# A streaming encoder layer on 8 cores: every second pair of weight chunks issued from GpSimd's queue

## The chip, the cores and the metric

One Trainium2 chip, all 8 cores, one launch of one program. Each core computes the layer for its own tokens (32 of the 256 prompt tokens, and on two of the cores 16 of the 32 sample tokens) and streams the whole set of weights from DRAM, some 125 MB. The cores exchange nothing. The metric is the device time in microseconds of the slowest core.

## The reference

Everything is float32. The layer has a sparse attention branch (A), a low-rank latent attention branch (B) and merge gates:

```python
xn = rmsnorm(h, norm_g)
aq, ak, av, agate, iq, ik, iw, cq, ckv, kr, bgate, mg = split_proj(xn @ w_in)   # 9872 columns
o_a = dsa_attend(...)                        # indexer, top-k keys, softmax
y_a = (o_a * jax.nn.silu(agate)) @ w_o_a
o_b = mla_attend(...)                        # w_uq, w_uk, w_uv, softmax
y_b = (o_b * jax.nn.silu(bgate)) @ w_o_b
g = jax.nn.sigmoid(mg)
m = g[..., :D_MODEL] * y_a + g[..., D_MODEL:] * y_b
h = h + m @ w_out
y = rmsnorm(h, final_g)
```

There is one layer, D_MODEL is 2048, 256 prompt tokens and 32 sample tokens behind 256 cached ones. The outputs are y and the new keys, values and latents.

## The kernel before

The program is written engine by engine: each engine has its own list of instructions, and they wait for each other through semaphores.

The weights are packed ahead of the launch into `rows`, one row for each of the 128 partitions, as 122 chunks in the order in which TensorE uses them (`ORDER`). A chunk is 2048 floats in a row (8 KB, 1,024 KB over the partitions); the last eight, `wlast`, are 512 floats. The names follow the matrices: `kv`, `iq`, `aq`, `cq`, `ag`, `bg` are parts of the input projection; `uq`, `uk`, `uv` the low-rank matrices; `mg0` to `mg3` the four groups of merge gates, eight chunks each; `wo` the two branch outputs; `wout` and `wlast` the last projection. The late part of the order is: `bg` (chunks 37 to 44), `uq`, `mg0` (48 to 55), `uk` (56, 57), `mg1` (58 to 65), `mg2` 0 to 3 (66 to 69), `uv` (70, 71), `mg2` 4 to 7 (72 to 75), `mg3` (76 to 83), `wo` (84 to 99), `wout` (100 to 113), `wlast` (114 to 121).

In SBUF there is a ring of ten chunks (`RING`, `ring`); chunk i lives in slot i % 10. `LOADS` groups the chunks into transfers: from chunk 4 to chunk 107 two neighbouring chunks are one transfer of 2,048 KB (16 KB to each partition), the others go alone. There are 70 transfers, named here by the number of their first chunk. SyncE issues all of them, in order (L312). Before the load of chunks i and i + 1 it waits until `chunk_used` has reached i + 2 - 10, that is until TensorE has used the chunks that lay in those slots. A load that has landed adds 16 to the semaphore of its first slot, `landed[i % RING]`; `landing_counts` works out for each chunk which semaphore and which count TensorE must wait for, and `taken` does the waiting.

TensorE's list, written out by hand, sets the order of the work: the main matmuls (`main`, L387) of a group of the projection, and between chunks of these the small pieces of the two attentions. The stretch that matters here is: `uk` (L584); `mg1` chunks 0 and 1; the branch A output (L592, L596); `mg1` 2 and 3; transposes (L417); `mg1` 4 and 5; the latent scores (L613 to L623); `mg1` 6 and 7; `mg2` 0 and 1; the latent output (L635, L641); `mg2` 2 and 3; `uv` (L652); and the rest of `mg2` and `mg3`. Then come `wo` (L687), `wout` (L709) and `wlast` (L717). After each chunk TensorE adds one to `chunk_used` (two after both chunks of `uv`).

GpSimd does little: memsets and copies at the start; then a wait for the first `mg0` chunk and three memsets (L356 to L358); then it waits for the end of the last projection and does one multiplication (L363). ScalarE issues a few small transfers of its own and one of 216 KB, the new keys and values (L890, 128 rows of 1,728 bytes).

Of the kernel before, what the change touches and what calls it, by code (L numbers as in the profile page):

```python
# [64 lines left out]
SLOT = 2048  # L65
RING = 10
# [4 lines left out]
def chunk_order():  # L71

    def some(name, first, end):
        return [(name, c) for c in range(first, end)]

    early = [("kv", 0, 1), ("iq", 0, 1), ("kv", 1, 2), ("iq", 1, 3), ("kv", 2, 3), ("iq", 3, 6), ("kv", 3, 4), ("iq", 6, 8),
             ("aq", 0, 1), ("kv", 4, 5), ("aq", 1, 4), ("kv", 5, 6), ("aq", 4, 7), ("kv", 6, 7), ("aq", 7, 8), ("cq", 0, 3),
             ("kv", 7, 8), ("cq", 3, 4), ("ag", 0, 3), ("kv", 8, 9), ("ag", 3, 8)]
    late = [("bg", 0, 8), ("uq", 0, 3), ("mg0", 0, 8), ("uk", 0, 2), ("mg1", 0, 8), ("mg2", 0, 4), ("uv", 0, 2), ("mg2", 4, 8),
            ("mg3", 0, 8), ("wo", 0, 16), ("wout", 0, KD - 2), ("wlast", 0, 8)]  # L80
    return [chunk for part in early + late for chunk in some(*part)]


ORDER = chunk_order()
NUMBER = {chunk: i for i, chunk in enumerate(ORDER)}
# [4 lines left out]
def row_starts():  # L90

    starts, at = {}, 0
    for name, c in ORDER:
        starts[name, c] = at
        at += WIDTHS[name]
    return starts, at


STARTS, ROW_END = row_starts()


def loads():

    made, i = [], 0
    while i < len(ORDER):
        n = 2 if 4 <= i < NUMBER["wout", 8] and i % RING % 2 == 0 and i % RING < RING - 1 else 1
        made.append((i, n))
        i += n
    return made


def landing_counts():

    counts, done = {}, [0] * RING
    for i, n in LOADS:
        done[i % RING] += 1
        for j in range(n):
            counts[i + j] = (i % RING, 16 * done[i % RING])
    return counts


LOADS = loads()
LANDING = landing_counts()


# [17 lines left out]
def hybrid_layer(nc, d):  # L143
    ctx = ExitStack()
    with ctx:
        def sem(name):
            return ctx.enter_context(nc.semaphore(name))
# [64 lines left out]
        ring_cols = ring[:].rearrange("p s n -> p (s n)")  # L212
# [22 lines left out]

        ps = ctx.enter_context(nc.psum_tensor("ps", [P, 8, 512], F32))

        landed = [sem(f"landed{i}") for i in range(RING)]
        chunk_used = sem("chunk_used")
        group_read = sem("group_read")  # L240
        kv_read = sem("kv_read")
# [42 lines left out]
        def chunk_done(name, c):  # L284

            return NUMBER[name, c] + 1
# [9 lines left out]
        @block.sync  # L296
        def _(sp):

            middle = HEAD + KD // 2 * NTOK
            for part, cols in enumerate((slice(0, middle), slice(middle, HEAD + KD * NTOK))):  # L300
                sp.dma_start(x_in[:, cols], d["rows"][:, X_START + cols.start:X_START + cols.stop]).then_inc(x_all_landed[part], 16)
            for i, n in LOADS:
                if i == 1:
                    sp.dma_start(table[:], d["rows"][:, TABLE_START:TABLE_START + TABLE]).then_inc(table_landed, 16)
                    sp.wait_ge(rope_cleared, 2)
                    sp.dma_start(rope_small[0:IDX_DIM // 4, :, :], d["rope_ik"]).then_inc(rope_landed, 16)
                    sp.dma_start(rope_small[IDX_DIM:IDX_DIM + ROPE // 2, :, :], d["rope_kr"]).then_inc(rope_landed, 16)
                    sp.dma_start(rope_ak[:], d["rope_ak"]).then_inc(rope_landed, 16)
                if i + n > RING:
                    sp.wait_ge(chunk_used, i + n - RING)  # L310
                first, width = STARTS[ORDER[i]], n * WIDTHS[ORDER[i][0]]
                sp.dma_start(ring_cols[:, SLOT * (i % RING):SLOT * (i % RING) + width],  # L312
                             d["rows"][:, first:first + width]).then_inc(landed[i % RING], 16)

            sp.wait_ge(y_ready, 1)
            sp.wait_ge(y_ready_act, 1)
            sp.dma_start(d["y"][0], hg[0:OWN]).then_inc(y_out, 16)
            sp.wait_ge(y_out, 2 * 16)

        @block.gpsimd  # L320
        def _(pool):
            pool.memset(x_own[:, :, OWN:SLOTS], 0.0).then_inc(own_cleared, 1)

            pool.memset(rope_small[0:IDX_DIM, 0, :], 1.0).then_inc(rope_cleared, 1)
            pool.memset(rope_small[0:IDX_DIM, 1, :], 0.0).then_inc(rope_cleared, 1)
            pool.memset(ones[:], 1.0).then_inc(ones_set, 1)
            pool.memset(eps, EPS).then_inc(eps_set, 1)
            pool.memset(picked[:], 0.0).then_inc(pads_cleared, 1)
            pool.memset(made[:, M_GATHER_S + OWN_S:MADE], 0.0).then_inc(pads_cleared, 1)

            def held(rows, first, count, cols):

                return x_all[rows, first:first + count, cols]

            seg, rest = slice(DEC, DEC + SEG), slice(DEC + SEG, OWN_FIRST)
            pool.wait_ge(x_all_landed[0], 16)
            for i in range(2):
                pool.tensor_copy(ckv_past[:, i, :].rearrange("p (k n) -> p k n", n=SEG), held(slice(0, P), 4 * i, 4, seg))\
                    .then_inc(pool_self, 1)
                pool.wait_ge(pool_self, 3 * i + 1)  # L340
                for n, (rows, to) in enumerate(((slice(0, 64), ik2), (slice(64, P), kr2))):
                    pool.tensor_copy(to[rows, P * i:P * i + P].rearrange("p (k n) -> p k n", n=REST),
                                     held(rows, 4 * i, 4, rest)).then_inc(pool_self, 1)
                    pool.wait_ge(pool_self, 3 * i + 2 + n)
                pool.sem_inc(past_taken, 1)
            pool.wait_ge(x_all_landed[1], 16)
            pool.tensor_copy(v_past[:].rearrange("p t (k n) -> p (t k) n", n=SEG), held(slice(0, P), 8, 4, seg))\
                .then_inc(past_taken, 1)
            for g in range(2):
                last = pool.tensor_copy(ak_t[:, g, 0:PAST].rearrange("p (k n) -> p k n", n=SEG),  # L350
                                        held(slice(0, P), 12 + 2 * g, 2, seg))
            last.then_inc(past_taken, 1)

            pool.wait_ge(ctok_copied, 3)
            pool.wait_ge(chunk_used, chunk_done("mg0", 0))
            pool.memset(o_lat[:], 0.0).then_inc(lat_cleared, 1)  # L356
            pool.memset(qr_s[:], 0.0).then_inc(lat_cleared, 1)
            pool.memset(og_a[:], 0.0).then_inc(lat_cleared, 1)  # L358

            bank, n, g, col = H_PARTS[1]  # L360
            pool.wait_ge(fg_copied, 1)
            pool.wait_ge(middle_copied, 1)
            pool.tensor_tensor(hg[:, g, col:col + n], m_part[:, 0, 0:n], final_g[:, g, col:col + n], ALU.mult)\  # L363
                .then_inc(h_weighted, 1)

        @block.tensor
        def _(pe):
            def taken(name, c, width):

                place, count = LANDING[NUMBER[name, c]]  # L370
                pe.wait_ge(landed[place], count)
# [357 lines left out]
        def _(act):  # L729
            def split_weights(v):  # L730

                place, count = LANDING[NUMBER["kv", v]]
                act.wait_ge(landed[place], count)
# [647 lines left out]
```

## Time and profile before

| | us |
|---|---|
| median of 2 runs | 387.07 |
| the two runs | 386.26, 387.88 |
| profiled execution, device time | 386.38 |
| its span, first to last instruction (core 4, the slowest) | 384.6 |
| spans of all cores | 377.1 to 384.6 |
| TensorE busy, of the span | 330.8 (86%) |
| VectorE, ScalarE, GpSimd busy | 102.2, 68.1, 9.3 |
| moved by DMA | 125.17 MB, mean 325 GB/s |

The profile is of one execution, read on its slowest core unless a core is named. A load's time runs from its issue to its landing, so it holds the time in which it stands behind loads issued before it. TensorE's busy time counts matmuls that overlap. The granted clock is the share of full speed (2.4 GHz) that the chip let TensorE run at.

### The profile page before, as it was taken

The numbers are of one execution on the slowest core, as the hardware profiler recorded it, in microseconds if no ns is written. First come the engines' busy times: TensorE is split into PE (matmuls) and PEld (weight loads), VectorE is DVE, ScalarE is ACT, GpSimd is POOL, SyncE is SP. The second block draws the span as 40 slices with busy tenths as digits, with TensorE's granted clock in tenths as the row PEclk, the third lists the DMA queues.
The fourth block names the chain that finished last, engine by engine and source line by source line (L and its number), as shares of the span: only waits on it lengthen the run. The fifth ranks groups of instructions, "written<-read, shape, count | busy, mean of one in ns | idle before, by whom it ended". The sixth has DMA issues, their size and how long they took to land.

```text
span 384.6 us, 4139 instructions; the slowest of 8 cores (377.1 to 384.6 us)
## 1 busy us (share of the span) xinstructions
PE 330.8 (86%) x1752; PEld 170.6 (44%) x1752; DVE 102.2 (27%) x266; ACT 68.1 (18%) x144; POOL 9.3 (2%) x24
## 2 busy tenths in 40 slices
PE   0299999999499999999999999999995857786874
PEld 0277677647384743333334464663331212242432
DVE  1989943230304595002300111004000010100003
ACT  2772202220305022212111112001010000000002
POOL 2300000000000000002000000000000000000000
PEclk9999999999988888888888888887899898998998
DMA  7999999999999979999999999949999999999992
GB/s 213 316 336 348 343 343 341 343 343 343 349 346 343 344 282 304 340 339 339 356 344 341 351 348 351 346 167 305 329 343 344 344 348 346 351 346 342 344 342 77
DMA packets 10938, 125.17 MB, mean 325 GB/s; under 512 B 1268, under 2 KB 1398, under 8 KB 2728
## 3 DMA queue, kind: packets, MB, share of 16 engines
q1 hardware_dynamic: 10704, 124.48, 94.7%
q10 hardware_dynamic: 216, 0.43, 0.3%
q8 instruction: 14, 0.23, 0.2%
q14 instruction: 4, 0.03, 0.0%
HBM read 124.29 MB, written 0.61 MB: 325 GB/s over the span
## 4 chain that ended last, share of the span: by engine, by line
PE 63%; DMA 31%; DVE 3%; ACT 1%; issue 1%; SPq 0%; ACTq 0%
DMA ring<-in_rows 31%; PE ps L387 30%; PE ps L407 4%; PE ps L408 4%; PE ps L409 4%; PE ps L417 3%; PE ps L687 2%; PE ps L709 2%; PE ps L528 2%; DVE w_lo L948 1%; PE ps L641 1%; PE ps L615 1%; PE ps L635 1%; PE ps L652 1%; PE ps L584 1%; DVE x_in L984 1%
## 5 line engine op out<-in xcount | busy, mean ns | idle before, releaser
L387 PE MATMUL ps<-ring,x_own 128*64 128x512 f32 (+1 forms) x576 | 143.3, 641 | 1.2 <-DMA ring<-in_rows 1.2
L387 PEld LDWEIGHTS ps<-ring,x_own 128*64 128x64 f32 x576 | 41.6, 148 | 75.8 <-issue 71.1
L407 PE MATMUL ps<-x_hi,w_hi 128*128 128x256 f32 x144 | 43.5, 302 | 17.2 <-DVE w_lo L948 17.2
L408 PE MATMUL ps<-x_lo,w_hi 128*128 128x256 f32 x144 | 42.4, 294 | 0.0
L409 PE MATMUL ps<-x_hi,w_lo 128*128 128x256 f32 x144 | 42.3, 294 | 0.0
L407 PEld LDWEIGHTS ps<-x_hi,w_hi 128*128 128x128 f32 x144 | 29.5, 205 | 21.9 <-DVE w_lo L948 17.4
L709 PE MATMUL ps<-ring,m_t 128*64 128x512 f32 (+1 forms) x168 | 27.7, 476 | 11.2 <-DMA ring<-in_rows 11.2
L408 PEld LDWEIGHTS ps<-x_lo,w_hi 128*128 128x128 f32 x144 | 29.4, 204 | 0.0
L409 PEld LDWEIGHTS ps<-x_hi,w_lo 128*128 128x128 f32 x144 | 29.4, 204 | 0.0
L948 DVE TENSOR_TENSOR w_lo<-ring,w_hi 128x512 fp32r<-128x512 f32 x36 | 22.5, 686 | 25.1 <-ACT w_hi L738 25.0
L738 ACT CAST w_hi<-ring 128x512 fp32r<-128x512 f32 x36 | 19.6, 617 | 50.8 <-DMA ring<-in_rows 46.5
L709 PEld LDWEIGHTS ps<-ring,m_t 128*64 128x64 f32 x168 | 12.1, 144 | 26.6 <-issue 12.6
L687 PE MATMUL ps<-ring,og_b_t 128*64 128x512 f32 x64 | 17.9, 709 | 6.3 <-DMA ring<-in_rows 6.3
L687 PE MATMUL ps<-ring,og_a 128*64 128x512 f32 x64 | 14.6, 596 | 6.5 <-DMA ring<-in_rows 6.5
L1215 DVE SCALAR_TENSOR_TENSOR m_part<-mg,ps 128x512 f32<-128x512 f32 x4 | 2.7, 687 | 64.7 <-PE ps L687 54.1
L687 PEld LDWEIGHTS ps<-ring,og_b_t 128*64 128x64 f32 x64 | 5.3, 161 | 18.2 <-issue 12.6
L1225 DVE COPY m_part<-ps 128x256 f32<-128x256 f32 x1 | 0.4, 425 | 43.6 <-PE ps L717 43.6
L687 PEld LDWEIGHTS ps<-ring,og_a 128*64 128x64 f32 x64 | 4.5, 136 | 16.3 <-issue 10.2
L897 ACT ACTIVATE m_t<-ps 128x512 f32<-128x512 f32 x2 | 1.2, 597 | 53.7 <-PE ps L417 53.7
L1158 DVE TENSOR_REDUCE soft<-ps 128x1 f32<-128x256 f32 (+1 forms) x6 | 2.6, 436 | 23.2 <-PE ps L618 10.4
L770 ACT ACTIVATE mg<-ps,stat 128x512 f32<-128x512 f32 x4 | 2.7, 687 | 29.0 <-PE ps L387 29.0
L743 ACT ACTIVATE x_hi<-x_in 128x256 fp32r<-128x256 f32 x16 | 6.6, 494 | 6.7 <-DMA x_in<-in_rows 6.7
(298 smaller groups left out, 269.6 us busy)
## 6 DMA issues: line engine op xcount, KB each, us to landing
ring<-in_rows SPq DMA_DIRECT2D x52, 2048.0 KB, 21.3
ring<-in_rows SPq DMA_DIRECT2D x10, 1024.0 KB, 25.1
ring<-in_rows SPq DMA_DIRECT2D x8, 256.0 KB, 14.9
x_in<-in_rows SPq DMA_DIRECT2D x1, 1040.0 KB, 7.3
x_in<-in_rows SPq DMA_DIRECT2D x1, 1024.0 KB, 10.8
table<-in_rows SPq DMA_DIRECT2D x1, 360.0 KB, 15.0
out_new_kv<-own_kv ACTq DMA_DIRECT2D x1, 216.0 KB, 12.8
out_y<-hg ACTq DMA_DIRECT2D x1, 192.0 KB, 2.6
```

Of the source, the lines that this page charges most:

```text
L387: last = nc.tensor.matmul(ps[64 * half:64 * half + 64, n % 2, 0:cols.stop - cols.start], x_own[:, k, :], w[:, i, cols], start=k == 0, stop ...
L407: nc.tensor.matmul(out, w_hi[:, k, :], x_hi[:, k, :], start=k == 0, stop=False)
L408: nc.tensor.matmul(out, w_hi[:, k, :], x_lo[:, k, :], start=False, stop=False)
L409: last = nc.tensor.matmul(out, lo[:, k, :], x_hi[:, k, :], start=False, stop=k == KD - 1)
L417: last = nc.tensor.transpose(ps[0:b.shape[1], bank, col:col + n], b, ident[0:n, 0:n])
L528: last = nc.tensor.matmul(ps[64 * half:64 * half + 64, 4, :], cq_t[:, k, :], w[:, k, :], start=k == 0, stop=k == KL - 1)
L584: last = nc.tensor.matmul(ps[64 * half:64 * half + 64, QABS_BANKS[2 * c + i], :], qn_t[:, 2 * c + i, half, :], w[:, 2 * i + half, :], star ...
L687: last = nc.tensor.matmul(ps[64 * half:64 * half + 64, Y_BANKS[group][b], :], og[:, k % 4, k // 4, :], w[:, i, 512 * half:512 * half + 512 ...
L709: last = nc.tensor.matmul(ps[64 * half:64 * half + 64, bank, 0:n], m_t[:, k // 8, k % 4, k // 4 % 2, :], w[:, 2 * g + half, col:col + n], ...
L738: nc.scalar.copy(hi, ring[:, place, cols]).then_inc(w_hi_done, 1)
L743: nc.scalar.activation(x_hi[:, k, :], x_all[:, k, :], ACT.Copy, scale=first_g[:, k:k + 1])\
L948: nc.vector.tensor_tensor(w_lo[:, place, cols], ring[:, place, cols], hi.bitcast(F32), ALU.subtract)\
```

## The change

From chunk 58 (the first of `mg1`) on, the two-chunk loads whose first chunk is a multiple of four are taken off SyncE's list and put on GpSimd's: 60, 64, 68, 72, 76, 80, 84, 88, 92, 96, 100 and 104, 12 loads and 24 x 1,024 KB of the stream. SyncE issues the pairs between them and everything from chunk 106 on. GpSimd's list gets them behind its three memsets and ahead of its last multiplication. Each waits for the same count of `chunk_used` as before. The loads of the two queues have semaphores of their own, so that a count belongs to one queue.

```diff
-    counts, done = {}, [0] * RING
+    counts, done = {}, [0] * (2 * RING)
     for i, n in LOADS:
-        done[i % RING] += 1
+        place = i % RING + (RING if (i, n) in POOL_LOADS else 0)
+        done[place] += 1
         for j in range(n):
-            counts[i + j] = (i % RING, 16 * done[i % RING])
+            counts[i + j] = (place, 16 * done[place])
...
+POOL_LOADS = [load for load in LOADS if load[1] == 2 and load[0] >= NUMBER["mg1", 0] and load[0] % 4 == 0]
...
-        landed = [sem(f"landed{i}") for i in range(RING)]
+        landed = [sem(f"landed{i}") for i in range(2 * RING)]
...
             for i, n in LOADS:
+                if (i, n) in POOL_LOADS:
+                    continue
...
+            for i, n in POOL_LOADS:
+                pool.wait_ge(chunk_used, i + n - RING)
+                first = STARTS[ORDER[i]]
+                pool.dma_start(ring_cols[:, SLOT * (i % RING):SLOT * (i % RING + n)],
+                               d["rows"][:, first:first + n * SLOT]).then_inc(landed[RING + i % RING], 16)
```

## Rows read from the trace of the kernel before

**Rows 1.** The page, chain that ended last, shares by engine.

```profile
PE 63%; DMA 31%; DVE 3%; ACT 1%; issue 1%; SPq 0%; ACTq 0%
```

**Rows 2.** The cores: span and mean granted clock.

```profile
core 0: 378.1 us, clock 0.967
...
core 2: 383.6 us, clock 0.889
...
core 4: 384.6 us, clock 0.896
```

**Rows 3.** Windows, core 4: length, PE PEld DVE ACT POOL busy, clock, DMA share, GB/s.

```profile
185.00:250.00 65.00, 65.00 (x261) 31.79 (x260) 9.13 (x38) 10.80 (x34) 0.00 (x0) 0.81 0.99 347
...
250.00:260.00 10.00, 10.00 (x90) 6.66 (x91) 0.69 (x1) 0.00 (x0) 0.00 (x0) 0.81 0.46 177
...
300.00:340.00 40.00, 29.82 (x154) 11.22 (x150) 3.44 (x5) 0.60 (x1) 0.00 (x0) 0.93 0.99 348
```

**Rows 4.** Windows, core 2, one stretch, same columns.

```profile
250.00:260.00 10.00, 10.00 (x66) 4.35 (x64) 4.49 (x21) 1.67 (x3) 0.00 (x0) 1.00 1.00 346
```

**Rows 5.** Waits of SyncE's queue: us in total, times, longest.

```profile
SPq L312 <- PE ps L387: 196.9, 32, 17.3
```

**Rows 6.** Timeline of TensorE, core 4: start, length, line, tiles, count.

```profile
199.27 4.38 PE L584 MATMUL ps<-ring,qn_t 128*64 128x512 f32 x16
203.48 4.38 PE L387 MATMUL ps<-ring,x_own 128*64 128x512 f32 x16
...
211.05 4.43 PE L387 MATMUL ps<-ring,x_own 128*64 128x512 f32 x16
```

**Rows 7.** Timeline of SyncE, core 4: issues of loads 56, 58, 60, 64, 76, 78.

```profile
175.71 0.33 SPq L312 DMA_DIRECT2D ring<-in_rows  x1
...
180.76 0.33 SPq L312 DMA_DIRECT2D ring<-in_rows  x1
...
185.55 0.33 SPq L312 DMA_DIRECT2D ring<-in_rows  x1
...
199.49 0.33 SPq L312 DMA_DIRECT2D ring<-in_rows  x1
...
242.49 0.33 SPq L312 DMA_DIRECT2D ring<-in_rows  x1
...
255.96 0.33 SPq L312 DMA_DIRECT2D ring<-in_rows  x1
```

**Rows 8.** DMA issues, core 4, loads 56, 58, 60, 76, 78: size, us to landing.

```profile
ring<-in_rows SPq DMA_DIRECT2D x1, 2048.0 KB, 18.1
...
ring<-in_rows SPq DMA_DIRECT2D x1, 2048.0 KB, 19.2
...
ring<-in_rows SPq DMA_DIRECT2D x1, 2048.0 KB, 21.9
...
ring<-in_rows SPq DMA_DIRECT2D x1, 2048.0 KB, 11.6
...
ring<-in_rows SPq DMA_DIRECT2D x1, 2048.0 KB, 9.6
```

**Rows 9.** Timeline, core 0: a load of SyncE and the transfer of ScalarE.

```profile
250.70 0.33 SPq L312 DMA_DIRECT2D ring<-in_rows  x1
...
253.20 0.38 ACTq L890 DMA_DIRECT2D out_new_kv<-own_kv  x1
```

**Rows 10.** DMA issues, core 0, the same two: size, us to landing.

```profile
ring<-in_rows SPq DMA_DIRECT2D x1, 2048.0 KB, 22.2
...
out_new_kv<-own_kv ACTq DMA_DIRECT2D x1, 216.0 KB, 11.8
```

**Rows 11.** Windows, core 0, before and during ScalarE's transfer.

```profile
240.00:257.00 17.00, 17.00 (x124) 8.13 (x124) 5.18 (x22) 1.88 (x4) 0.00 (x0) 1.00 1.01 345
257.00:264.40 7.40, 6.61 (x32) 2.01 (x28) 0.00 (x0) 0.48 (x1) 0.00 (x0) 1.00 1.00 340
```

**Rows 12.** Windows, core 4, behind a wait of TensorE for the ring.

```profile
298.90:302.30 3.40, 3.40 (x10) 1.19 (x9) 0.00 (x0) 0.00 (x0) 0.00 (x0) 0.50 1.03 357
```

## The prediction

> **What bounds the kernel now.** I read the chain first: 63% of it is TensorE, 31% the weight stream from DRAM, and the two alternate, so neither share says where a change counts [rows 1]. Next the cores, since the time is that of the slowest: core 4 needs 384.6 us at a mean granted clock of 0.896, core 0 only 378.1 us at 0.967 [rows 2]. The profiled run took 386.38 us, so 1.8 us lie around core 4's span.
>
> The windows show which limit holds where on core 4. From 185 to 250 us both are full: TensorE 65.00 us of 65 at a granted clock of 0.81, DMA 347 GB/s. From 250 to 260 TensorE is still full, but the DMA engines drop to a share of 0.46 and 177 GB/s: the ring is full of chunks that TensorE has not used. From 300 on it is the reverse: DMA share 0.99, TensorE 29.8 us of 40 [rows 3]. Core 2, at clock 1.00, has no such hole: 346 GB/s from 250 to 260 [rows 4]. So on core 4 the end is set thus: TensorE is late until about 256, the stream stands still for it, and what is left of the stream runs at its rate to the end. A microsecond that TensorE loses before 256 is a microsecond of the total.
>
> Last, SyncE's own waits: 196.9 us of them, in 32 waits, end on a main matmul [rows 5]. SyncE has time to spare; issuing is no limit, and taking 12 issues off it is worth nothing by itself.
>
> **What is removed and added.** SyncE loses 12 issues of 2,048 KB (chunks 60, 64, 68, ... 100, 104), 0.33 us each [rows 7], 4.0 us in all, hidden behind its waits. GpSimd gets 12 waits and 12 issues. Nothing on its queue is held up: ahead stand three memsets behind the first mg0 chunk, behind it only the multiplication for the last normalisation, which waits until the end of the projection, long after chunk 104 is asked for. Neither queue holds up the other: each load still waits for the same count of used chunks. Bytes, destinations and matmuls stay. GpSimd's own price for an issue stands in no row; SyncE's is 0.33 us, and ten times that still lies within the delay that I allow below, so it gets no term of its own.
>
> **What is moved: the order of arrival.** This part costs. Today one queue serves the loads in order. At 347 GB/s a load of 2,048 KB takes 2.097 MB / 347 GB/s = 6.0 us. The loads of chunks 56, 58 and 60 are asked for at 175.71, 180.76 and 185.55 [rows 7] and land 18.1, 19.2 and 21.9 us later [rows 8]: at 193.8, 200.0 and 207.4. TensorE takes them up at 199.3, 203.5 and 211.1 [rows 6], so each is 3.5 to 5.5 us early. That is all the slack there is.
>
> How a second queue shares the 16 engines can be read from the one big transfer that ScalarE issues. On core 0 it is asked for at 253.20, after a load of 2,048 KB at 250.70 [rows 9]. The load lands 22.2 us after its issue (272.9), the later transfer 11.8 us (265.0) [rows 10]. So it did not stand behind SyncE's backlog. It is 128 rows, 8 for each engine; if they take turns with SyncE's rows of 16 KB (at 347/16 = 21.7 GB/s 0.76 us, its own 1.7 KB 0.08 us), 8 turns are 6.7 us, and 5.1 us remain for the way from the issue to the first turn and from the last turn to the landing. I take turns row by row, and 4 us to the first turn; the ends are 0 and 5.1.
>
> The Trainium skill (DMA: Bandwidth & Descriptors, section Queues, rings and completion order) says that an engine goes round its queues and drains a whole packet, several descriptors, before it switches. The overtaking agrees with the going round; no run here shows how large a packet of GpSimd's is. With all 8 rows of a load in one turn, GpSimd's load would be through sooner, and SyncE's would lose the same 6.0 us to it.
>
> Now the walk on core 4, each queue at half rate while both have work. Chunk 60, now GpSimd's, is asked for at 185.6 and starts at 189.6. SyncE's load 56 has 193.8 - 189.6 = 4.2 us left, takes 8.4 and lands at 198.0, still before 199.3. Load 60 has 1.8 us left and is done at 201.6; SyncE's load 58 has then had 1.8 of its 6.0. Load 64 (GpSimd) is asked for at 199.49 [rows 7] and starts at 203.5; 58, alone until then, has 2.3 left, takes 4.6 and lands at 208.1. TensorE wants it at 203.5: **a stall of 4.6 us**, while half the stream goes to load 64, whose chunks come two pairs of chunks and the attention scores later. With no delay to the first turn the same walk puts 58 at 211.8, a stall of 8.3; with 5.1 us at 207.0, one of 3.5.
>
> There is no cover: TensorE has no idle time to give from 185 to 250, so the stall moves back everything up to load 78, which waits for mg2's chunk 3 and is asked for at 255.96. The load ahead of it, asked for at 242.49, landed 11.6 us later, at 254.1 [rows 7, 8]. The hole in the stream that begins there grows by the stall.
>
> To this a part for the clock. Where TensorE waited for the stream, 298.9 to 302.3 ran at a granted 0.50 (1.2 GHz) [rows 12]. Such a piece after the new stall loses 3.4 x (1 - 0.50/0.81) = 1.3 us; I count it once. The lower end is nothing.
>
> After 286 the pairs land in another order, GpSimd's early and SyncE's late, but the ring holds five loads, the stream has work throughout, and after chunk 104 all loads are SyncE's again. I put this at nothing. If the stream ran empty there, a time would cost what the first load after the hole takes over 6.0: 9.6 us for load 78 [rows 8], 3.6 us.
>
> **The sum**, against the profiled run: 386.38 + 4.6 + 1.3 = 392.3 us. The median of the two runs, 387.07, lies 0.7 above it, which makes 393.0. Bounds of this case: 386.4 + 3.5 and 386.4 + 8.3 + 1.3, 390 to 396.
>
> **Rivals.**
> - *Nothing is lost.* The same bytes go through the same engines. If GpSimd's rows wait behind SyncE's backlog, or the slowest core of a run is one with core 2's clock and no hole in its stream, the time stays at 385 to 389. Against it: core 0's overtaking transfer, and core 4 is the slowest. The Trainium skill (DMA: Bandwidth & Descriptors, section Issuing engines are not separate DMA queues) says that issuing from several engines saves the issue time alone; by that rule the time is this one, 387.
> - *GpSimd's queue is the slow one.* If its turn is a quarter of SyncE's, load 60 gets a fifth of the stream while SyncE has work. From 189.6 SyncE has 4.2 + 6.0 + 6.0 + 6.0 us of loads, which at four fifths last 28 us, to 217.4; load 60, wanted at 211.1, lands at about 218. A stall of 6.9 us, and perhaps a second one of the kind in a later pair: with the clock 386.4 + 8.2 to 386.4 + 15.1, 395 to 402. With each GpSimd load a tenth dearer instead: 12 x 0.6 = 7.2 us more, 394, or 400 on top of the stall. Nothing in the profile speaks for it or against it, as GpSimd issues no transfer now. The Trainium skill (the same page, section SWDGE vs HWDGE vs iDMA) names packets of preferably at most 4,096 B on GpSimd's path, a quarter of a row here; no run here shows it.
> - *Faster: two queues fill the stream better.* For it: a window of 3.4 us on core 4 reached 357 GB/s [rows 12]. Against it: the DMA share is 0.99 already [rows 3], and while two queues ran side by side on core 0 the rate was 340 GB/s, against 345 just before [rows 11]. From 186 to 375 at 357 in place of 347 would give 189 x (1 - 347/357) = 5.3 us, 382; two per cent, 7.7 us, begin at 347 / (1 - 7.7/189) = 362 GB/s.
>
> **Chances.** Overtaking with a stall 0.48 (two thirds of it under 394.8), nothing lost 0.18, GpSimd slow 0.22, faster 0.12 (0.09 of it under 379.3). About 2% is what a measurement of this kernel tells from no change: 379.3 to 394.8 around the median. Faster 0.09; within 2% 0.32 + 0.18 + 0.03 = 0.53; slower 0.16 + 0.22 = 0.38. The range from 385 to 403 leaves out the gain (0.12) and the far end of the slow queue (some 0.08); the likeliest case's own range is 390 to 396.
>
> **What would show it.** Right: on core 4 TensorE waits for the ring shortly after 203, where it did not before; load 60 lands some 6 us earlier and 58 some 8 us later; the hole after 254 is longer by the stall; the rate elsewhere stays near 347 GB/s. Wrong: 58 still lands near 200; or 60 itself comes after 211 (a slow GpSimd queue); or the rate with both queues is clearly above 347; or the slowest core is one whose stream has no hole.

## The result, and the profile after

| | before | changed |
|---|---|---|
| median, us | 387.03 (10 runs) | 394.45 (11 runs) |
| lowest to highest | 386.22 to 389.17 | 391.47 to 397.76 |
| ratio | | 1.015, 95% interval 1.0114 to 1.0187 |
| profiled execution, us | 386.38 | 397.38 |
| its span, core 4 | 384.6 | 395.3 |

The change made the kernel slower by 1.1 to 1.9%, less than the 2% that the forecast took a measurement to tell from no change. The ratio on the median before is 392.8 us; 393 was forecast. The ratio leaves out the longest runs; the medians of all lie 7.4 us or 1.9% apart, and the profiled execution is one of the longer ones, so that part of its 11 us is not the change's. The decomposition below separates the two.

The page of the changed kernel: its head, the two queues of the stream, and the issues (engine, count, size, median us to landing):

```profile
span 395.3 us, 4139 instructions; the slowest of 8 cores (380.9 to 395.3 us)
...
q1 hardware_dynamic: 8976, 99.32, 73.8%
q0 software_dynamic: 1728, 25.17, 18.2%
...
ring<-in_rows SPq DMA_DIRECT2D x40, 2048.0 KB, 16.5
ring<-in_rows POOLq DMA_DIRECT2D x12, 2048.0 KB, 17.6
```

GpSimd's 12 loads make 1,728 packets, 144 a load: the 128 rows of 16 KB and 16 small ones. Its packets are rows, just as SyncE's are. While loads of both queues are under way on core 4, from 195 to 200 us, the two move equally many (queue, packets, MB, share of the packets' time):

```profile
q0 software_dynamic: 58, 0.95, 54.1%
q1 hardware_dynamic: 56, 0.82, 45.8%
```

So they do take turns. The first row of load 60 starts at 194.89, 4.45 us after the issue below, and the last at 206.72, 11.8 us later, about twice the 6.0 us that a load takes alone.

Now the walk of the prediction, with the issues of loads 56, 58, 60, 64 and 78 on core 4 (SyncE's and GpSimd's timelines; these answer to [rows 7]):

```profile
180.32 0.33 SPq L316 DMA_DIRECT2D ring<-in_rows  x1
...
185.38 0.33 SPq L316 DMA_DIRECT2D ring<-in_rows  x1
...
190.44 0.72 POOL L367 DMA_DIRECT2D ring<-in_rows  x1 [5.49 <-PE ps L397]
...
204.39 0.54 POOL L367 DMA_DIRECT2D ring<-in_rows  x1 [13.23 <-PE ps L397]
...
266.72 0.33 SPq L316 DMA_DIRECT2D ring<-in_rows  x1
```

and the landings of 56, 58, 60 and 78 (the DMA issues, for [rows 8]):

```profile
ring<-in_rows SPq DMA_DIRECT2D x1, 2048.0 KB, 21.6
...
ring<-in_rows SPq DMA_DIRECT2D x1, 2048.0 KB, 26.8
...
ring<-in_rows POOLq DMA_DIRECT2D x1, 2048.0 KB, 18.0
...
ring<-in_rows SPq DMA_DIRECT2D x1, 2048.0 KB, 9.0
```

From issue to landing load 56 takes 3.5 us longer than before, 58 takes 7.6 longer (26.8 for 19.2), and 60, issued last of the three, 3.9 less (18.0 for 21.9). Load 60 is in at 208.4, load 58 only at 212.2. TensorE meets exactly that (its timeline, for [rows 6]; in brackets the idle time ahead and what ended it):

```profile
203.89 4.38 PE L594 MATMUL ps<-ring,qn_t 128*64 128x512 f32 x16
212.20 6.40 PE L397 MATMUL ps<-ring,x_own 128*64 128x512 f32 x16 [3.93 <-DMA ring<-in_rows]
...
221.81 4.43 PE L397 MATMUL ps<-ring,x_own 128*64 128x512 f32 x16
```

A wait of 3.93 us stands where there was none, and the 16 matmuls behind it take 6.40 us, against 4.38 for the same ones before. The windows of core 4 show why, and what follows (same columns as [rows 3]):

```profile
30.00:110.00 80.00, 80.00 (x480) 53.45 (x479) 33.49 (x84) 15.20 (x29) 0.00 (x0) 0.81 1.00 344
...
210.50:217.40 6.90, 5.20 (x14) 1.50 (x16) 0.00 (x0) 0.00 (x0) 0.00 (x0) 0.50 0.97 351
245.00:250.00 5.00, 5.00 (x25) 1.95 (x23) 0.46 (x3) 1.67 (x4) 0.00 (x0) 0.81 0.08 33
256.00:270.00 14.00, 14.00 (x101) 9.74 (x101) 1.57 (x5) 0.39 (x3) 0.00 (x0) 0.81 0.47 171
300.00:340.00 40.00, 27.89 (x106) 9.54 (x108) 2.75 (x4) 1.57 (x3) 1.59 (x3) 0.88 1.00 345
```

From 210.5 to 217.4 the granted clock is 0.50, the 1.2 GHz level. TensorE, later by all this, leaves the ring full: from 245 to 250 the stream moves 33 GB/s, a hole that did not exist, and the old hole follows (171 GB/s). From 300 on the rate is 345 GB/s, against 348 before.

**Where the time went.** Load 78's issue cuts the run into three parts. Until load 56 is asked for, core 4 needs 180.32 us, 4.6 more than before; no load of GpSimd's has been issued by then. Its granted clock from 30 to 110 was 0.81; before, the same stretch read:

```profile
30.00:110.00 80.00, 73.57 (x508) 51.94 (x507) 33.09 (x84) 15.74 (x31) 0.00 (x0) 0.98 1.00 343
```

So this part is the clock of that execution. From the issue of 56 to that of 78: 266.72 - 180.32 = 86.40 us, against 255.96 - 175.71 = 80.25. **That is 6.15 us, the change's**: 3.93 of wait, 2.0 of the slower matmuls (6.40 - 4.38), 0.2 of rest. From the issue of 78 to the end of the span: 395.3 - 266.72 = 128.6 us, before 384.6 - 255.96 = 128.6. Nothing is lost after it and nothing given back.

Core 4 is the hardest hit of its kind. Core 5 had the same clock, 0.81, around these loads in both executions: it waits 2.12 us for load 58, and its stretch from the issue of 56 to that of 78 grows by 3.65 us (83.91 for 80.26). Cores 2 and 3, at 0.81 there only in the changed kernel's execution, wait 1.83 and 3.58 us.

**Cores at full clock around these loads lose as much.** This was not forecast. Core 0 ran at a mean of 0.952 and its span grew from 378.1 to 384.1 us [rows 2]:

```profile
core 0: 384.1 us, clock 0.952
...
core 4: 395.3 us, clock 0.843
```

Core 0, from 225 to 262 us, before and then after:

```profile
225.00:262.00 37.00, 37.00 (x223) 18.63 (x221) 7.43 (x33) 5.30 (x14) 0.00 (x0) 1.00 1.00 346
```

```profile
225.00:262.00 37.00, 37.00 (x221) 21.48 (x217) 8.39 (x35) 4.07 (x14) 1.58 (x3) 1.00 0.82 288
```

Before, its stream had no hole. After, 37 x (1 - 288/346) = 6.2 us of it are missing, which is the 6.0 us of its span. TensorE's timeline on core 0, at `uk` and at load 58, before and after, tells how:

```profile
192.30 3.65 PE L584 MATMUL ps<-ring,qn_t 128*64 128x512 f32 x16 [1.12 <-DMA ring<-in_rows]
198.40 5.35 PE L387 MATMUL ps<-ring,x_own 128*64 128x512 f32 x16 [2.45 <-DMA ring<-in_rows]
```

```profile
198.22 3.65 PE L594 MATMUL ps<-ring,qn_t 128*64 128x512 f32 x16 [2.44 <-DMA ring<-in_rows]
208.13 6.50 PE L397 MATMUL ps<-ring,x_own 128*64 128x512 f32 x16 [6.26 <-DMA ring<-in_rows]
```

This core already lived from hand to mouth here: it waited for both loads before the change too. Both loads being later, it gets through the first chunks of mg1 at 214.6 instead of 203.8, 10.9 us later. That is more than the stream's lead over TensorE further on, so the ring fills and the stream stops for the difference. How long the lead is can be read at load 78, which is asked for when TensorE has used mg2's chunk 3. On core 0, before and then with load 60 alone on GpSimd (an experiment below), its issue and its landing:

```profile
243.77 0.33 SPq L312 DMA_DIRECT2D ring<-in_rows  x1
...
ring<-in_rows SPq DMA_DIRECT2D x1, 2048.0 KB, 15.9
```

```profile
250.04 0.33 SPq L316 DMA_DIRECT2D ring<-in_rows  x1
...
ring<-in_rows SPq DMA_DIRECT2D x1, 2048.0 KB, 9.7
```

Asked for 6.3 us later, it lands at the same 259.7. In the changed kernel it is asked for at 254.65, 10.9 us later than before, and lands 10.3 us after that, at 264.9, 5.3 us later. So the lead is some 6 us, and what goes beyond it is lost.

### The profile page after: what moved, and what is told of

It reads as the page before. It is cut to its first block, busy times and chain, and to the rows that moved or that the text cites. A ratio compares the mean times of both kernels' runs of the same rounds, so it can differ in the third digit from the quotient of the medians.

```text
span 395.3 us, 4139 instructions; the slowest of 8 cores (380.9 to 395.3 us)
## 1 busy us (share of the span) xinstructions
PE 346.5 (88%) x1752; PEld 179.8 (45%) x1752; DVE 101.9 (26%) x266; ACT 68.1 (17%) x144; POOL 15.9 (4%) x36
## 3 DMA queue, kind: packets, MB, share of 16 engines
q0 software_dynamic: 1728, 25.17, 18.2%
## 4 chain that ended last, share of the span: by engine, by line
PE 70%; DMA 28%; DVE 0%; issue 0%; ACT 0%; SPq 0%; ACTq 0%
PE ps L397 33%; DMA ring<-in_rows 28%; PE ps L417 5%; PE ps L418 5%; PE ps L419 5%; PE ps L719 3%; PE ps L427 2%; PE ps L697 2%; PE ps L538 2%; PE ps L651 1%; PE ps L625 1%; PE ps L645 1%; PE ps L727 1%; PE ps L662 1%; PE ps L631 1%; PE ps L710 1%
## 5 line engine op out<-in xcount | busy, mean ns | idle before, releaser
L397 PE MATMUL ps<-ring,x_own 128*64 128x512 f32 (+1 forms) x576 | 153.9, 682 | 3.9 <-DMA ring<-in_rows 3.9
L397 PEld LDWEIGHTS ps<-ring,x_own 128*64 128x64 f32 x576 | 44.0, 156 | 84.8 <-issue 78.1
L417 PE MATMUL ps<-x_hi,w_hi 128*128 128x256 f32 x144 | 46.0, 319 | 17.5 <-DVE w_lo L958 17.5
L419 PE MATMUL ps<-x_hi,w_lo 128*128 128x256 f32 x144 | 44.7, 310 | 0.0
L418 PE MATMUL ps<-x_lo,w_hi 128*128 128x256 f32 x144 | 44.5, 309 | 0.0
L417 PEld LDWEIGHTS ps<-x_hi,w_hi 128*128 128x128 f32 x144 | 32.5, 226 | 23.0 <-DVE w_lo L958 17.5
L719 PE MATMUL ps<-ring,m_t 128*64 128x512 f32 (+1 forms) x168 | 26.8, 467 | 8.6 <-DMA ring<-in_rows 8.6
L418 PEld LDWEIGHTS ps<-x_lo,w_hi 128*128 128x128 f32 x144 | 32.7, 227 | 0.0
L419 PEld LDWEIGHTS ps<-x_hi,w_lo 128*128 128x128 f32 x144 | 32.3, 225 | 0.0
L367 POOL DMA_DIRECT2D ring<-in_rows x12 | 6.6, 546 | 143.7 <-PE ps L397 92.5
L1015 DVE TENSOR_TENSOR lat<-ps,r_all 128x256 f32<-128x256 f32 x4 | 1.7, 425 | 31.3 <-PE ps L419 31.3
```

The costliest lines, as they stand in the source:

```text
L367: pool.dma_start(ring_cols[:, SLOT * (i % RING):SLOT * (i % RING + n)], d["rows"][:, first:first + n * SLOT]).then_inc(landed[RING + i % R ...
L397: last = nc.tensor.matmul(ps[64 * half:64 * half + 64, n % 2, 0:cols.stop - cols.start], x_own[:, k, :], w[:, i, cols], start=k == 0, stop ...
L417: nc.tensor.matmul(out, w_hi[:, k, :], x_hi[:, k, :], start=k == 0, stop=False)
L418: nc.tensor.matmul(out, w_hi[:, k, :], x_lo[:, k, :], start=False, stop=False)
L419: last = nc.tensor.matmul(out, lo[:, k, :], x_hi[:, k, :], start=False, stop=k == KD - 1)
L719: last = nc.tensor.matmul(ps[64 * half:64 * half + 64, bank, 0:n], m_t[:, k // 8, k % 4, k // 4 % 2, :], w[:, 2 * g + half, col:col + n], ...
```

## The experiments

The ratio compares whole runs, whatever the clock of their cores, and its interval is wide for it; so beside each ratio stand the median spans of the cores at like clock, a mean granted one over 0.93 or one of 0.86 to 0.915. The kernel before, in 29 runs beside the experiments: 378.2 us for 162 cores at the higher clock, 384.1 for 67 at the lower one. (The changed kernel's ratio is to its own ten runs of before, median 387.03; some others are to 17 of the 29.) The time is 1.5 to 2.3 us longer than the slowest span.

| kernel | median us | ratio, 95% interval | higher clock: span (cores) | lower clock: span (cores) |
|---|---|---|---|---|
| before | 386.64 | | 378.2 (162) | 384.1 (67) |
| changed | 394.45 | 1.015, 1.0114 to 1.0187 | 382.4 (30) +4.2 | 388.5 (58) +4.4 |
| 60 and 64 on GpSimd | 391.48 | 1.0186, 1.0114 to 1.0258 | 382.6 (36) +4.4 | 387.6 (12) +3.5 |
| 60 and 64 on ScalarE | 392.48 | 1.0122, 0.9957 to 1.0288 | 382.4 (30) +4.2 | 387.9 (14) +3.8 |
| 60 alone | 389.47 | none given | 378.5 (38) +0.3 | 386.6 (10) +2.5 |
| 64 alone | 384.20 | 1.0035, 0.9989 to 1.0081 | 378.4 (80) +0.2 | 384.9 (16) +0.8 |
| 68, 72, ... 104 | 387.30 | 1.0073, 1.0017 to 1.0129 | 379.8 (58) +1.6 | 384.5 (36) +0.4 |
| all twelve, three held | 387.88 | 1.0133, 1.0044 to 1.0222 | 380.1 (26) +1.9 | 384.7 (22) +0.6 |
| 84, 88, ... 104 | 386.50 | 1.004, 0.9935 to 1.0145 | 378.6 (62) +0.4 | 384.6 (27) +0.5 |
| everything from 72 on | 383.82 | 1.0059, 1.0034 to 1.0084 | 379.1 (74) +0.9 | 383.2 (18) -0.9 |

The few cores under 0.86 or between the two are left out, core 4 of the profile above among them. Counted with the lower clock, those under 0.86 make it +5.0 us for the changed kernel (66 cores), +5.2 for ScalarE's two (18) and -0.2 for everything from 72 on (22), and change little elsewhere.

An estimate of the spread, by drawing whole runs anew: the 95% intervals of the differences of 3.5 us and more begin at 2.6 us or above, and those of the smaller ones at the higher clock end at 2.5 or below. At the lower clock the smaller ones can hardly be told from nothing, nor load 60 alone (1.0 to 4.2) from load 64 alone (-0.4 to 2.5). The lower-clock group also mixes two kinds of core: in the kernel before, cores 2 and 3 had 0.81 until about 186 us and full clock at load 58, cores 4 and 5 had it from about 111 to 272.

The theory: a second queue takes turns with the first, so that a load issued later lands earlier, and in this place the loads thrown back (56 and 58) had no slack. The rivals: GpSimd's queue is dearer per load; the loss is in the stretch that is bound by the stream.

### Two loads of twelve

```diff
-POOL_LOADS = [load for load in LOADS if load[1] == 2 and load[0] >= NUMBER["mg1", 0] and load[0] % 4 == 0]
+POOL_LOADS = [load for load in LOADS if load[0] in (60, 64)]
```

> GpSimd issues only loads 60 and 64; the other ten go back to SyncE. Theory (overtaking of loads 56 and 58 while TensorE has no slack): the whole loss is here, load 58 lands after TensorE wants it, one wait of 3.5 to 5 us there, and with the slower clock behind it 4 to 7 us over the kernel before, ratio 1.010 to 1.018. Rival (GpSimd's queue is dearer per load): two loads of twelve, about a sixth of the loss, under 1.5 us, ratio under 1.004. Rival (the loss is in the stretch bound by the stream, after 286 us): no loss, ratio 1.000.

The two loads make the whole loss, +4.4 us at the higher clock where the changed kernel has +4.2, and +3.5 of +4.4 at the lower. A price per load would have made a sixth of it; the other ten loads, all those of the stretch bound by the stream among them, were SyncE's again. TensorE's timeline on this run's slowest core, core 2, at `uk` and at load 58:

```profile
202.87 3.65 PE L594 MATMUL ps<-ring,qn_t 128*64 128x512 f32 x16 [1.14 <-DMA ring<-in_rows]
214.73 6.30 PE L397 MATMUL ps<-ring,x_own 128*64 128x512 f32 x16 [8.20 <-DMA ring<-in_rows]
```

The wait is 8.2 us instead of the expected 3.5 to 5. I had only core 4's slack in view; core 2, at full clock here, already waits for `uk`. The ratio, 1.0186, lies at the upper edge of the expected 1.010 to 1.018.

### The same two, issued by ScalarE

```diff
+            load_pair(*POOL_LOADS[0])      # act.wait_ge(chunk_used, ...) and act.dma_start(...)
             exponentials(0, probs_a, A_SCALE)
+            load_pair(*POOL_LOADS[1])
```

> Loads 60 and 64 alone as in the run of GpSimd's two, but issued by ScalarE, at places of its list where it is idle and the count that they wait for is about to be reached. Theory (any second queue takes turns with SyncE's): the same loss as with GpSimd's two, 4 to 7 us, ratio 1.010 to 1.018, and a wait of TensorE at load 58. Rival (something of GpSimd's own way of issuing): no loss, ratio under 1.004.

The same loss with GpSimd out of it, +4.2 and +3.8 us, and on the slowest core, again core 2, nearly the same wait:

```profile
202.87 3.65 PE L589 MATMUL ps<-ring,qn_t 128*64 128x512 f32 x16 [1.84 <-DMA ring<-in_rows]
214.84 5.43 PE L392 MATMUL ps<-ring,x_own 128*64 128x512 f32 x16 [8.31 <-DMA ring<-in_rows]
```

The ratio's interval here is too wide to say it by itself; the spans at like clock and the wait do. It is the second queue, not whose it is.

### The other ten

```diff
-... load[0] >= NUMBER["mg1", 0] and load[0] % 4 == 0]
+... load[0] >= NUMBER["mg2", 2] and load[0] % 4 == 0]
```

> The complement: GpSimd issues loads 68, 72, ... 104 (ten of the twelve), and 60 and 64 go back to SyncE. Theory: load 68 and those behind it overtake only loads that come 10 us or more before TensorE wants them, so TensorE does not stall in the gates; the time is that of the kernel before within 2 us, ratio 0.997 to 1.006. Rival (dearer queue): ten twelfths of the loss, 4 to 6 us, ratio 1.010 to 1.016. Rival (loss after 286 us): all of the loss.

At the lower clock +0.4 us, so the loss is gone there with ten of twelve loads still on GpSimd. On core 6, the slowest, TensorE takes up load 58's chunks without a wait:

```profile
199.58 4.38 PE L594 MATMUL ps<-ring,qn_t 128*64 128x512 f32 x16
203.78 4.38 PE L397 MATMUL ps<-ring,x_own 128*64 128x512 f32 x16
```

At the higher clock 1.6 us remain, and the ratio of 1.0073 is a little over the expected 1.006. Here the expectation of no stall in the gates missed. On core 0, at full clock, load 62 lands at 214.4 instead of 210.8, overtaken by load 68, and TensorE waits for it, which it did not before:

```profile
214.46 5.29 PE L397 MATMUL ps<-ring,x_own 128*64 128x512 f32 x16 [3.91 <-DMA ring<-in_rows]
```

Core 5 waits 6.50 us for load 66. So on these cores load 68 too throws back loads without slack. That this makes the 1.6 us is likely, but no run separates it.

### All twelve, three of them held back

```diff
             for i, n in POOL_LOADS:
                 pool.wait_ge(chunk_used, i + n - RING)
+                if i < NUMBER["mg2", 4]:
+                    place, count = LANDING[i - 4]
+                    pool.wait_ge(landed[place], count)
```

> All twelve loads stay on GpSimd, but it issues 60, 64 and 68 only after the load four chunks ahead (56, 60, 64) has landed, so that they can overtake little. Theory: load 58 lands before 204 us of a core like core 4 before, no wait of TensorE at it, ratio 0.998 to 1.006. Rival (dearer queue): nothing changes against the changed kernel, ratio 1.011 to 1.019.

At the lower clock +0.6 us instead of +4.4: with most of the overtaking taken away the same twelve loads on the same queue cost next to nothing, as expected. At the higher clock +1.9 instead of +4.2; there the hold is too strict for load 60 itself. Core 3 (at 0.887 in the mean, but at full clock in this stretch, as all cores of this profile) waits only 0.57 us for load 58 now, and 4.92 for load 60, which is asked for only when load 56 is in and lands at 216.9, no sooner than SyncE's load 62 (216.8):

```profile
205.59 3.65 PE L400 MATMUL ps<-ring,x_own 128*64 128x512 f32 x16 [0.57 <-DMA ring<-in_rows]
216.96 6.45 PE L400 MATMUL ps<-ring,x_own 128*64 128x512 f32 x16 [4.92 <-DMA ring<-in_rows]
```

The ratio of 1.0133 lies over the expected range of 0.998 to 1.006, so by that measure the expectation missed; its interval, 1.0044 to 1.0222, holds both the range's edge and the changed kernel's 1.015. The medians, 387.88 and 386.64, are 0.3% apart. The case for the hold rests on the spans at like clock and on the wait for load 58.

### Load 60 alone, load 64 alone

```diff
+POOL_LOADS = [load for load in LOADS if load[0] == 60]     # and, in the other kernel, == 64
```

> GpSimd issues load 60 alone. The walk of the prediction: load 58 shares the stream with 60 until that is done and then has it alone, lands some 2.3 us after TensorE wants it instead of 4.6. Theory: about half of the loss, 2 to 3.5 us over the kernel before, ratio 1.004 to 1.010. Rival (any dearer issue of GpSimd's): a twelfth, nothing measurable.

> GpSimd issues load 64 alone. Theory: its turns begin when load 58 is already in, so it takes from load 60 alone, which then lands at the moment at which TensorE wants it: a wait of half a microsecond at most, 0 to 1 us over the kernel before, ratio 0.998 to 1.004. If loads 60 and 64 cost the same each, the rival that every load on GpSimd has its price, as much as load 60 alone.

At the lower clock +2.5 and +0.8 us, inside both expectations, but their intervals overlap, and neither profile has a core at 0.81 around these loads, for which the walk was made; so how the stall divides between the two loads is not shown. For load 64 the wait itself missed: half a microsecond at most was expected, and core 4 of that run, at full clock here, waits 4.05 us for load 60:

```profile
215.74 5.73 PE L397 MATMUL ps<-ring,x_own 128*64 128x512 f32 x16 [4.05 <-DMA ring<-in_rows]
```

At the higher clock either alone costs 0.2 to 0.3 us and both together 4.4, which no price per load can make: one load's delay is within the stream's lead of some 6 us (load 78 on core 0 is asked for 6.3 and 4.4 us later and lands when it did before), both together are not.

### One queue again, GpSimd's

```diff
+POOL_LOADS = [load for load in LOADS if load[0] >= NUMBER["mg2", 4]]   # singles and wlast too
```

> From chunk 72 on GpSimd issues everything, SyncE nothing: 18 pairs and 14 single chunks on GpSimd, one queue again after the change-over, which lies where loads come 12 us and more before they are wanted. Theory (the order of arrival costs, not GpSimd's queue): the time of the kernel before, 0 to 1.5 us more, ratio 0.997 to 1.005. Rival (GpSimd's queue is dearer per load): at 0.4 us a pair (the 5 us of the changed kernel over its 12) some 10 us more, ratio 1.02 and above.

32 loads on GpSimd instead of 12, and +0.9 us at the higher clock, -0.9 (-0.2 with all cores) at the lower: the queue by itself is not dear. Its windows on core 2 from 300 to 340, with all of the stream on it:

```profile
300.00:340.00 40.00, 28.66 (x158) 11.33 (x160) 3.44 (x5) 0.75 (x2) 4.70 (x9) 0.96 1.00 346
```

346 GB/s, as SyncE's queue has it (348 [rows 3]). The ratio, 1.0059, is a little above the expected 1.005 and far from the 1.02 of a dear queue. The change-over was not as harmless as expected: loads 72 and 74 overtake SyncE's load 70 (`uv`), which on core 0 lands at 249.6 instead of 235.0, and TensorE waits for it:

```profile
249.77 5.85 PE L662 MATMUL ps<-ring,o_lat 128*64 128x128 f32 x64 [7.73 <-DMA ring<-in_rows]
```

The span of this core is 378.7 us against 378.1 before, so a wait of 7.73 us is absorbed almost whole.

### Only in the stretch bound by the stream

```diff
-... load[0] >= NUMBER["mg1", 0] and load[0] % 4 == 0]
+... load[0] >= NUMBER["wo", 0] and load[0] % 4 == 0]
```

> GpSimd issues every second pair only from the two branch outputs on (84, 88, ... 104), in the stretch that is bound by the stream. Theory and the prediction's term of nothing after 286 us: the time of the kernel before, 0 to 0.5 us more. If the one microsecond that remained with loads 68 to 104 on GpSimd comes from this stretch, 1 us more; if it comes from loads 68 to 80 around the hole, nothing.

+0.4 and +0.5 us in the spans, an interval of the ratio that holds both no change and one per cent. The term of nothing after 286 us stands within half a microsecond, and most of the 1.6 us of the ten loads at the higher clock is not from here.

## Why the prediction was right, and where it was not

- **Issuing was no limit.** Right: no ratio measured lies under 1, with up to 32 issues fewer on SyncE's queue.
- **Turns row by row.** Right: 58 packets of one queue to 56 of the other, and the rows of load 60 take 11.8 us where the walk had 12.0 and a turn of a whole load would take 6.0. The size is off for one load: 60 took 3.9 us less to land than before, where the walk had 5.8 (from 207.4 to 201.6) or "some 6", mostly because it left out the 1.7 us from the start of the last row to the landing; 58 took 7.6 more, where it had about 8.
- **The stall of 4.6 us on core 4.** 3.93 measured, and 1.83 to 3.58 on the three other cores at this clock. The 4 us to the first turn were 4.45 for load 60 and 4.43 for load 64.
- **The clock, 1.3 us.** The mechanism was right, the size was not: it cost 2.0 us, since the low level lasted 6.9 us instead of the 3.4 seen before [rows 12]. The two errors cancel: 5.9 us in the sum, 6.15 in the trace. That is partly luck, and so is 393.0 beside 392.8: core 5 lost 3.65 us in the same stretch, and cores at like clock lost 4.2 to 5.0.
- **No cover; the hole grows by the stall.** Right in the sum (6.15 us between the issues of 56 and 78). In detail there are two holes, a new one at 245 and the old one.
- **Nothing after 286.** Right on core 4, with 128.6 us from load 78 to the end in both; 0.4 to 0.5 us in the run with the late loads alone.
- **"If ... the slowest core of a run is one with core 2's clock and no hole in its stream, the time stays at 385 to 389".** This step failed. Cores at the higher clock went from 378.2 to 382.4 us, as much as the others. I read a stream without a hole as slack, and did not ask how much: on core 0 TensorE already waited for loads 56 and 58 before the change, and a delay of 10.9 us was more than the stream's lead of some 6. Load 60 alone, whose delay of 6.3 us those cores do absorb, shows that the absorption exists and about where it ends.
- **GpSimd's queue slow.** Refuted by the same loss from ScalarE's queue and by 346 GB/s with the stream on GpSimd alone. The Trainium skill (DMA: Bandwidth & Descriptors, section SWDGE vs HWDGE vs iDMA) names packets of preferably at most 4,096 B on GpSimd's path. The trace differs, and decides: of the 144 packets of a load 128 are rows of 16 KB.
- **Two queues fill the stream better.** Refuted: 345 GB/s after, 348 before, in the same stretch.

The Trainium skill (DMA: Bandwidth & Descriptors, section Issuing engines are not separate DMA queues) says that transfers issued by several engines run on the same 16 DMA engines, and that this saves the issue time alone. The trace agrees for the rate, 345 GB/s against 348. The time differs: at the same rate the order of arrival alone cost 1.5%.

## What to carry to other kernels

A second queue for a prefetched stream is a change of order: the loads on it overtake what the first queue already holds, and while both queues have work each gets half of the engines. Before splitting a stream, write next to each load when it lands and when it is wanted, on each kind of core; where the difference is smaller than the time on the engines of the loads that may overtake it (here 3.5 to 5.5 us against 6.0 for one), one queue in order of need is better. And a wait of TensorE is not yet a loss: ask how long the stream's lead is (some 6 us here) before taking a stream that never stands still for slack.

## What the runs showed of the hardware that was not expected

- GpSimd's issue of a 2,048 KB load took 0.72 us the first time and 0.54 the next, against SyncE's 0.33; neither shows in the time.
- The first row of a GpSimd load started 4.45 and 4.43 us after its issue (loads 60 and 64, core 4) while SyncE's queue had work.
- A wait of 3.93 us cost half as much again in clock: 6.9 us at the 1.2 GHz level, 2.0 us lost.
- Which cores run at 0.81 and from when differs from execution to execution, in pairs: core 4 from 30 to 110 us had 0.98 in one and 0.81 in the other, worth 4.6 us of its span by the time of load 56.
